# Cached keys in 256-byte pieces, turned in 32 x 32 squares by VectorE instead of in whole blocks by TensorE

## The chip, the cores and the metric

The kernel runs on one core of one Trainium2 chip. The metric is the time of one launch on the device in microseconds (us); the time before is the median of three runs.

## The reference

One step of a 4-layer decoder for 256 prompt tokens and 8 x 8 sample tokens (320 columns in all), width 1024. Each layer has a token mixer (RG-LRU, Mamba-2 SSD, HGRN2, RG-LRU again) and then cross-attention to 256 memory tokens with 4 heads of 256. Prompt tokens attend to keys and values made from a memory input; each of the 8 sample sequences attends to its own cached keys and values, read from HBM: per layer 8 x 256 x 4 x 256 floats of each. All is float32.

```python
def memory_cross_attn(x, mem_k, mem_v, w_q, w_o):
    bsz, L, _ = x.shape
    q = (x @ w_q).reshape(bsz, L, X_HEADS, X_HEAD_DIM)
    s = jnp.einsum('blhd,bmhd->bhlm', q, mem_k.astype(q.dtype)).astype(F32) * (X_HEAD_DIM ** -0.5)
    p = jax.nn.softmax(s, axis=-1).astype(x.dtype)
    o = jnp.einsum('bhlm,bmhd->blhd', p, mem_v.astype(x.dtype)).reshape(bsz, L, D_MODEL)
    return o @ w_o
```

## The kernel before

Activations lie with features on the partitions: a tile is 128 features by 320 token columns, and 8 tiles (`KD`) make the width. The order of the work is written out by hand, one program for each engine, with counting semaphores between them.

**Weights** come through four slots (`raw`, `put`), 1 MB each, all issued by SyncE. ScalarE copies a half of 128 columns to `wh` in a rounded form (`split`, L1720), GpSimd subtracts that to get the rest in `wl` (`low`, L1695), and TensorE makes a projection tile of three sums of 8 matmuls, high by high, high by low, low by high (`project`, L767; L773, L774, L778). The key and value projections of the memory read `raw` as it is (`memory`, L1460, and `values`, L1469).

**The attention stage** on TensorE is in this order: keys of the memory; the 8 query tiles (`project`), each evicted by VectorE (L2936, the query copy) and each bank used again four tiles later; prompt scores (L1543), for which all query copies must be done; then the cached keys; the prompt output (L1573); one sum for values of the next layer's memory; the turned sample probabilities (L1583); sample outputs (L1604); the output projection; more memory values of the next layer, and the sum of the squares of the new residual (`sum_squares`, L800), which the norm ahead of the next mixer waits for.

**Cached keys** come as 16 blocks a layer (sequence and half), each [128 keys x 1024], by one DMA of 512 KB (`cache`, L636 to L647), into a ring of slots (`KB_SLOT`); the 16 value blocks follow through the same ring. Six key blocks (`EARLY`) are issued as soon as the mixer's output has been read, the others between query weights and after. A block must be turned, so that features are on partitions:

```python
for n in range(1, 16):
    turn_cache(n)
    cache_scores(n - 1)
    if n in (5, 6, 11, 12):
        prompt_turn(n // 8, (n - 5) % 6)
```

`turn_cache` is eight TensorE transposes of 128 x 128 into two PSUM banks (L1526); ScalarE evicts one bank (L2194) and VectorE the other (the helper `copy`, L2265) into `at_kbt`, which has two buffers. `cache_scores` (L1529 to L1538) is then eight matmuls, 16 records in the trace, with 32 query columns as weights and 128 keys moving; the four heads use four column groups of the array, 32 wide each. The prompt's softmax runs in the same loop: maxima by VectorE (L2950), exponentials by ScalarE (L2184) into one buffer `at_pp` for both token blocks, scaling by VectorE (L2959), transposes by TensorE (`prompt_turn`, L1554), evictions by VectorE. The scaled memory tiles for the next layer (`memory_norm`, L2391) are VectorE's filling.

Of the kernel before, what the change touches and what calls it, by code (L numbers as in the profile page):

```python
# [26 lines left out]
P = 128  # L27
D = 1024
# [99 lines left out]
def trunk(nc, A, RES):  # L128
    with ExitStack() as ctx:
# [7 lines left out]
        shared = {"lam_abs": ("par_read", 1, 2), "lb_diff": ("par_read", 1, 3), "sd_sel": ("par_read", 1, 4),  # L137
# [186 lines left out]

        w_rg = lambda l: A["rg_w_in"][l]
# [53 lines left out]
        at_kbt = c(2, KD, P)  # L379
# [18 lines left out]
        at_kb += [work[:, 5120:6144], work[:, 0:D], work[:, D:2 * D]]  # L398
        KB_SLOT = [n % CACHED for n in range(28)] + [CACHED, CACHED + 1, CACHED + 2, 28 % CACHED]

        def cached_count(L, n):

            return 16 * (L * KB_SLOT.count(KB_SLOT[n]) + KB_SLOT[:n + 1].count(KB_SLOT[n]))
# [10 lines left out]
        def _(sp):  # L414
# [217 lines left out]
            def attention(layer, stores=None):  # L632

                def cache(n):
# [7 lines left out]
                    elif slot == CACHED:  # L642
                        for h in range(2):
                            sp.wait_ge(*past(f"at_k_out{h}", 32 * (layer + 1)))
                    elif slot > CACHED:
                        sp.wait_ge(*past("at_cs_full", 16 * (layer + 1)))
                    sp.dma_start(at_kb[slot], src).then_inc(S(f"at_kb_in{slot}"), 16)  # L647
# [36 lines left out]
                for n in range(SQUARES, CACHED):  # L684
                    cache(n)
                if layer:
# [17 lines left out]
                for n in [*range(CACHED, 16), 28, *range(16, 28), 29, 30, 31]:  # L704
                    cache(n)
# [26 lines left out]
        def _(pe):  # L732
# [16 lines left out]
            def low(half, j):  # L749
                assert units.n % 2 == half  # L750
                return wl[:, units.n // 2 % SLOTS, j, half * P:(half + 1) * P]
# [56 lines left out]
            def sum_added(n, bank, upto, rest=()):  # L808
# [3 lines left out]
                for k in rest:  # L812
                    pe.wait_ge(*past("sq_ready", n * KD + k + 1))
# [631 lines left out]
            def attention(L):  # L1445
                def memory(n):
# [10 lines left out]
                    for k in range(KD):  # L1457
                        if n == 0:
                            pe.wait_ge(*past("mem_normal", 2 * KD * L + k + 1))
                        mm = pe.matmul(ps[:, n % 4, 0:NMEM], raw[:, block % SLOTS, k, n % 2 * P:(n % 2 + 1) * P], memh[:, k, :],  # L1460
# [58 lines left out]
                def turn_cache(n):  # L1519
                    kb = cached(n)  # L1520
                    for g in range(2):
                        if n:
                            pe.wait_ge(*past(f"at_kbt{g}_ready", seen + n))
                        for j in range(4):
                            c = 4 * g + j
                            mm = pe.transpose(ps[:, 4 + g, j * P:(j + 1) * P], kb[:, c * P:(c + 1) * P], ident[:])  # L1526
                        mm.then_inc(S("at_kb_used" if g else "at_kbt_full"), 1)

                def cache_scores(n):  # L1529
                    b, a = n // 2, n % 2  # L1530
# [7 lines left out]
                    mm.then_inc(S("at_cs_full"), 1)  # L1538
# [8 lines left out]
                def prompt_turn(T, g):  # L1547

                    pe.wait_ge(*past("at_pp_ready", 2 * L + T + 1))
                    if T or g:  # L1550
                        pe.wait_ge(*past("at_ppt_read", 4 * L + 2 * T + g))
                    for h in range(2):
                        for a in range(2):
                            mm = pe.transpose(ps[:, 6, (2 * h + a) * P:(2 * h + a + 1) * P], at_pp[:, 2 * g + h, a * P:(a + 1) * P], ident[:])  # L1554
# [1510 lines left out]
```

## Time and profile before

| What | Value |
|---|---|
| median of 3 runs | 2000.47 us (1999.58 to 2001.61) |
| the profiled execution | 2002.32 us, span 2000.5 us |
| granted TensorE clock, mean | 0.987 |
| busy: PE, DVE, ACT, POOL | 97%, 62%, 46%, 51% of the span |
| DMA | 324.64 MB, mean 162 GB/s |

PE is TensorE, PEld its weight loads, DVE VectorE, ACT ScalarE, POOL GpSimd, SP SyncE (SPq its DMA queue). Records of matmuls overlap, since they are pipelined: from one to the next, starts are to be compared, not durations added. A float32 matmul shows as two records.

### The profile page before, as it was taken

The numbers are of one execution on the slowest core, as the hardware profiler recorded it, in microseconds if no ns is written. First come the engines' busy times: TensorE is split into PE (matmuls) and PEld (weight loads), VectorE is DVE, ScalarE is ACT, GpSimd is POOL, SyncE is SP. The second block draws the span as 40 slices with busy tenths as digits, with TensorE's granted clock in tenths as the row PEclk, the third lists the DMA queues.
The fourth block names the chain that finished last, engine by engine and source line by source line (L and its number), as shares of the span: only waits on it lengthen the run. The fifth ranks groups of instructions, "written<-read, shape, count | busy, mean of one in ns | idle before, by whom it ended". The sixth has DMA issues, their size and how long they took to land.

```text
span 2000.5 us, 35695 instructions
## 1 busy us (share of the span) xinstructions
PE 1946.4 (97%) x13930; PEld 1763.9 (88%) x13930; DVE 1243.0 (62%) x2220; ACT 929.5 (46%) x1555; POOL 1011.8 (51%) x1251
## 2 busy tenths in 40 slices
PE   9999999999999999999999999999999999999997
PEld 7998988798888998797889999998997889999976
DVE  6887434346887778655147877777464157874452
ACT  4767422344655555342354444443243347774333
POOL 5767623126555655150356666665641347776602
PEclk9999999999999999999999999999999999999998
DMA  5444567435444444486353444444586344455860
GB/s 172 141 137 143 160 220 261 167 100 175 130 131 133 139 135 153 124 298 235 116 169 109 131 131 131 144 144 149 161 306 221 130 146 137 139 158 167 286 231 27
DMA packets 332615, 324.64 MB, mean 162 GB/s; under 512 B 19768, under 2 KB 313056, under 8 KB 332448
## 3 DMA queue, kind: packets, MB, share of 16 engines
q1 hardware_dynamic: 330944, 321.49, 50.4%
q8 instruction: 111, 1.82, 0.4%
q10 hardware_dynamic: 1504, 0.87, 0.2%
q14 instruction: 56, 0.46, 0.1%
HBM read 292.16 MB, written 29.61 MB: 161 GB/s over the span
## 4 chain that ended last, share of the span: by engine, by line
PE 61%; DVE 9%; ACT 3%; issue 1%; DMA 1%; POOL 1%; SPq 0%; ACTq 0%; DVEq 0%
PE ps L773 8%; PE ps L774 8%; PE ps L778 8%; PE ps L1460 4%; PE ps L1263 3%; PE ps L1469 2%; PE ps L1526 2%; PE ps L763 2%; DVE work L2550 2%; PE ps L764 2%; PE ps L765 2%; PE ps L890 1%; PE ps L1337 1%; PE ps L1604 1%; PE ps L1543 1%
## 5 line engine op out<-in xcount | busy, mean ns | idle before, releaser
L1695 POOL TENSOR_TENSOR wl<-raw,wh 128x256 fp32r<-128x256 f32 x1216 | 1004.3, 861 | 956.6 <-ACT wh L1720 956.3
L1720 ACT ACTIVATE wh<-raw 128x1024 fp32r<-128x1024 f32 x302 | 309.8, 1053 | 207.9 <-PE ps L778 51.6
L773 PE MATMUL ps<-Hh,wh 128*128 128x320 f32 x1200 | 369.3, 321 | 2.5 <-DVE gate_area L2570 0.9
L774 PE MATMUL ps<-Hl,wh 128*128 128x320 f32 x1200 | 357.3, 311 | 0.0
L773 PEld LDWEIGHTS ps<-Hh,wh 128*128 128x128 f32 x1200 | 227.8, 190 | 10.3 <-DVE gate_area L2570 1.7
L774 PEld LDWEIGHTS ps<-Hl,wh 128*128 128x128 f32 x1200 | 227.9, 190 | 2.2
L2265 DVE TENSOR_SCALAR work<-ps 128x512 f32<-128x512 f32 (+8 forms) x220 | 100.4, 474 | 169.3 <-PE ps L873 39.8
L778 PE MATMUL ps<-Hh,wl 128*128 128x320 f32 x1200 | 200.7, 309 | 0.0
L778 PEld LDWEIGHTS ps<-Hh,wl 128*128 128x128 f32 x1200 | 182.6, 188 | 0.1
L773 PE MATMUL ps<-Oh,wh 128*128 128x320 f32 x512 | 152.2, 310 | 3.7 <-DVE Ol L3011 3.7
L774 PE MATMUL ps<-Ol,wh 128*128 128x320 f32 x512 | 151.1, 308 | 0.0
L763 PE MATMUL ps<-Oh,wh 128*128 128x320 f32 x400 | 126.8, 317 | 1.6 <-DVE gate_area L2570 0.9
L764 PE MATMUL ps<-Ol,wh 128*128 128x320 f32 x400 | 124.1, 310 | 0.0
L765 PE MATMUL ps<-Oh,wl 128*128 128x320 f32 x400 | 124.0, 310 | 0.0
L2322 DVE TENSOR_TENSOR work<-work 128x320 f32<-128x320 f32 x80 | 41.1, 514 | 132.0 <-ACT work L2227 105.8
L1460 PE MATMUL ps<-work,raw 128*128 128x256 f32 x512 | 113.8, 379 | 0.0
L1469 PE MATMUL ps<-raw,work 128*128 128x256 f32 x512 | 113.3, 379 | 0.0
L1469 PEld LDWEIGHTS ps<-raw,work 128*128 128x128 f32 x512 | 96.7, 190 | 13.5
L1460 PEld LDWEIGHTS ps<-work,raw 128*128 128x128 f32 x512 | 96.5, 190 | 13.5
L773 PEld LDWEIGHTS ps<-Oh,wh 128*128 128x128 f32 x512 | 96.0, 187 | 4.7 <-DVE Ol L3011 4.7
L774 PEld LDWEIGHTS ps<-Ol,wh 128*128 128x128 f32 x512 | 95.9, 187 | 0.0
L2194 ACT ACTIVATE work<-ps 128x512 f32<-128x512 f32 x64 | 38.4, 600 | 110.2 <-PE ps L1526 110.2
(442 smaller groups left out, 3923.6 us busy)
## 6 DMA issues: line engine op xcount, KB each, us to landing
raw<-rg_w_in SPq DMA_DIRECT2D x128, 256.0 KB, 3.6
raw<-hg_w_in SPq DMA_DIRECT2D x128, 256.0 KB, 5.0
raw<-ssd_w_in SPq DMA_DIRECT2D x96, 256.0 KB, 4.1
work<-cache_mem_k SPq DMA_DIRECT2D x40, 512.0 KB, 6.7
work<-cache_mem_v SPq DMA_DIRECT2D x40, 512.0 KB, 5.2
raw<-rg_w_out SPq DMA_DIRECT2D x64, 256.0 KB, 3.6
raw<-x_w_k SPq DMA_DIRECT2D x64, 256.0 KB, 3.6
raw<-x_w_v SPq DMA_DIRECT2D x64, 256.0 KB, 3.8
```

The source lines that it names most:

```text
L763: pe.matmul(out, high(*wi), mh, start=start, stop=False)
L764: pe.matmul(out, high(*wi), ml, start=False, stop=False)
L765: return pe.matmul(out, low(*wi), mh, start=False, stop=stop)
L773: pe.matmul(ps[:, bank, 0:n], high(half, k), mh[:, k, 0:n], start=(k == 0), stop=False)
L774: pe.matmul(ps[:, bank, 0:n], high(half, k), ml[:, k, 0:n], start=False, stop=False)
L778: mm = pe.matmul(ps[:, bank, 0:n], low(half, k), mh[:, k, 0:n], start=False, stop=(k == 7))
L1263: mm = pe.matmul(out, x[:, k, t0:t0 + P], w(k), start=(k == 0 and n == 0), stop=(k == KD - 1 and n == 2))
L1460: mm = pe.matmul(ps[:, n % 4, 0:NMEM], raw[:, block % SLOTS, k, n % 2 * P:(n % 2 + 1) * P], memh[:, k, :], start=(k == 0), stop=(k == KD - 1))
L1469: mm = pe.matmul(ps[:, bank, 256 * a:256 * a + 256], memh[:, k, a * P:(a + 1) * P], raw[:, block % SLOTS, k, :], start=(k == 0), stop=(k = ...
L1695: ins = pool.tensor_tensor(out, src, wh[:, parted(n) % HALVES, r:r + 2].bitcast(F32), ALU.subtract)
L1720: act.activation(wh[:, nx.n % HALVES], raw[:, slot, :, half * P:(half + 1) * P], ACT.Copy).then_inc(hi_ready, 1)
L2265: return ts(out, src, 1.0, None, MUL)
```

## The change

The cached keys are not turned by TensorE any more.

- A key block comes by four DMAs, one for each quarter q of the features of a head: 32 partitions get every fourth key, in pieces of 64 floats (256 bytes). VectorE turns the block in place in one instruction, in squares of 32 x 32, reading and writing with a step of two floats (`turn_keys`). Then partition 32q + x holds the features 64q + 2x and 64q + 2x + 1 of each head.
- So the two feature tiles of a head are its even and its odd features. The query weights are split with a step of two (`unit_of`), as `wl` is read (`by_head`), and so are the weights of the memory's keys; the memory keys are put back in order on their way out.
- Scores read the keys from the ring slot itself: the moving operand steps by 256 floats within four keys, then by two.
- 14 blocks are turned in pairs behind the query copies 0 to 6, the last two after the prompt's second scaling. The ring is reordered (`RING`), with two slots more for keys; key loads are issued in other portions.
- The prompt's turned probabilities get three PSUM banks and ScalarE's eviction.
- At the end of the first three layers GpSimd adds squares 1 to 4 to square 0 (`add_squares`), and TensorE sums four tiles instead of eight (`sum_pooled`).

```diff
+        POOLED = 4
-        at_kbt = c(2, KD, P)
+        kb13, kb14 = c(D), c(D)
-        at_kb += [work[:, 5120:6144], work[:, 0:D], work[:, D:2 * D]]
-        KB_SLOT = [n % CACHED for n in range(28)] + [CACHED, CACHED + 1, CACHED + 2, 28 % CACHED]
+        at_kb += [work[:, 5120:6144], kb13, kb14]
+        KEYS = 14
+        RING = [*range(EARLY), *range(SQUARES, CACHED), EARLY, CACHED + 1, CACHED + 2]
+        KB_SLOT = RING + RING[0:2] + RING[2:] + [CACHED] + RING[0:3]
+        def by_head(v, half):
+            return v.rearrange("p (x e) -> p x e", e=2)[:, :, half]
+        def unit_of(v, n):
+            half = n % 2
+            if any(q <= n < q + KD for q in Q_AT):
+                return v.rearrange("p k (x e) -> p k x e", e=2)[:, :, :, half]
+            return v[:, :, half * P:(half + 1) * P]
+        def turned_keys(slot):
+            return at_kb[slot].rearrange("p (r j e) -> p r e j", j=32, e=2)
+        TURN_BANK = (4, 5, 6, 4)
...
@@ SyncE: cache(n) @@
-                    sp.dma_start(at_kb[slot], src).then_inc(S(f"at_kb_in{slot}"), 16)
+                    if n < 16:
+                        keys = src.rearrange("(j a) (h q x) -> q j (a h) x", a=4, h=XH, q=4)
+                        for q in range(4):
+                            to = at_kb[slot][32 * q:32 * q + 32].rearrange("p (r x) -> p r x", r=4 * XH)
+                            sp.dma_start(to, keys[q]).then_inc(S(f"at_kb_in{slot}"), 16)
+                    else:
+                        sp.dma_start(at_kb[slot], src).then_inc(S(f"at_kb_in{slot}"), 16)
@@ SyncE: attention @@
-                for n in range(SQUARES, CACHED):
+                for n in range(EARLY, EARLY + 2):
                     cache(n)
                 if layer:
                     store_keys(0)
                     query(2)
                     query(3)
                     store_keys(1)
+                for n in range(EARLY + 2, EARLY + 5):
+                    cache(n)
                 sp.wait_ge(*past("h_ready", KD * (2 * layer + 2)))
-                for n in range(EARLY, SQUARES):
+                for n in range(EARLY + 5, KEYS):
                     cache(n)
...
-                for n in [*range(CACHED, 16), 28, *range(16, 28), 29, 30, 31]:
+                for n in [28, *range(KEYS, 28), 29, 30, 31]:
@@ TensorE @@
+            def sum_pooled(L, n, bank):
+                pe.wait_ge(*past("sq_pooled", L + 1))
+                pe.matmul(ps[:, bank, 0:NT], ones[:], SQ[:, 0], start=True, stop=False)
+                for k in range(POOLED + 1, KD):
+                    pe.wait_ge(*past("sq_ready", n * KD + k + 1))
+                    mm = pe.matmul(ps[:, bank, 0:NT], ones[:], SQ[:, k], start=False, stop=(k == KD - 1))
+                mm.then_inc(S("ssq_full"), 1)
...
-                def turn_cache(n):
-                    kb = cached(n)
-                    for g in range(2):
-                        if n:
-                            pe.wait_ge(*past(f"at_kbt{g}_ready", seen + n))
-                        for j in range(4):
-                            c = 4 * g + j
-                            mm = pe.transpose(ps[:, 4 + g, j * P:(j + 1) * P], kb[:, c * P:(c + 1) * P], ident[:])
-                        mm.then_inc(S("at_kb_used" if g else "at_kbt_full"), 1)
                 def cache_scores(n):
                     b, a = n // 2, n % 2
-                    pe.wait_ge(*past("at_kbt0_ready", seen + n + 1))
-                    pe.wait_ge(*past("at_kbt1_ready", seen + n + 1))
+                    pe.wait_ge(*past("at_kb_turned", seen + n + 1))
+                    keys = at_kb[KB_SLOT[n]].rearrange("p (a h j e) -> p h e j a", a=4, h=XH, e=2)
...
-                        mm = pe.matmul(ps[rows, 7, at:at + P], at_qz[:, b, c, :], at_kbt[:, n % 2, c, :],
+                        mm = pe.matmul(ps[rows, 7, at:at + P], at_qz[:, b, c, :], keys[:, c // 2, c % 2],
...
-                turn_cache(0)
                 pe.wait_ge(*past("at_qz_ready", L + 1))
-                for n in range(1, 16):
-                    turn_cache(n)
-                    cache_scores(n - 1)
-                    if n in (5, 6, 11, 12):
-                        prompt_turn(n // 8, (n - 5) % 6)
-                cache_scores(15)
+                for n in range(16):
+                    cache_scores(n)
+                    if n in (4, 12):
+                        prompt_turn(n // 8, 0)
+                        prompt_turn(n // 8, 1)
...
-                sum_squares(5 + 4 * L, 7)
+                sum_pooled(L, 5 + 4 * L, 7)
@@ GpSimd @@
+            def add_squares(L):
+                n = 5 + 4 * L
+                for k in range(1, POOLED + 1):
+                    pool.wait_ge(*past("sq_ready", n * KD + k + 1))
+                    if k > 1:
+                        steps.sync()
+                    ins = pool.tensor_tensor(SQ[:, 0], SQ[:, 0], SQ[:, k], ALU.add)
...
             for n in PARTED:
+                if n in MIX_AT[1:]:
+                    add_squares(MIX_AT.index(n) - 1)
                 low(n)
@@ ScalarE: after its query splits @@
-                for n in range(16):
-                    act.wait_ge(*past("at_kbt_full", seen + n + 1))
-                    if n >= 2:
-                        act.wait_ge(*past("at_cs_full", seen + n - 1))
-                    act.activation(at_kbt[:, n % 2, 0:4, :], ps[:, 4, :].rearrange("p (c m) -> p c m", c=4), ACT.Copy).then_inc(S("at_kbt0_ready"), 1)
-                    if n in (1, 7):
-                        prompt_exp(n // 7)
+                prompt_exp(0)
+                prompt_exp(1)
+                for T in range(2):
+                    for g in range(2):
+                        prompt_turned(T, g)
@@ VectorE @@
+                def turn_keys(n):
+                    slot = KB_SLOT[n]
+                    wait(f"at_kb_in{slot}", cached_count(L, n))
+                    dve.transpose(turned_keys(slot), turned_keys(slot)).then_inc(S("at_kb_turned"), 1)
                 for t in range(KD):
                     dve.wait_ge(used, Q_AT[L] + t + 1)
                     ts(at_q[:, t], ps[:, t % 4, 0:NT], 256.0 ** -0.5, None, MUL).then_inc(S("at_q_ready"), 1)
+                    if t < KEYS // 2:
+                        turn_keys(2 * t)
+                        turn_keys(2 * t + 1)
...
                 prompt_max(0)
-                for n in range(16):
...
+                prompt_scale(0)
+                prompt_max(1)
+                if L < DEPTH - 1:
+                    memory_norm(L + 1, range(0, 4))
+                prompt_scale(1)
+                for n in range(KEYS, 16):
+                    turn_keys(n)
+                if L < DEPTH - 1:
+                    memory_norm(L + 1, range(4, KD))
```

## Rows read from the trace of the kernel before

**Rows 1.** The page, part 1, TensorE alone: busy us, share of the span, instructions.
```profile
PE 1946.4 (97%) x13930; PEld 1763.9 (88%) x13930; DVE 1243.0 (62%) x2220; ACT 929.5 (46%) x1555; POOL 1011.8 (51%) x1251
```

**Rows 2.** Costliest groups by line: transposes of cached keys; busy us, mean ns, idle before.
```profile
L1526 PE MATMUL ps<-ident,work 128*128 128x128 f32 x320 | 44.5, 278 | 4.5 <-DVE work L2265 2.2 <-ACT work L2194 1.4
```

**Rows 3.** Timeline, second layer, prompt scores to prompt output; start us, us, engine, line.
```profile
905.41 7.17 PE L1543 MATMUL ps<-work 128*128 128x256 f32 x32 [0.58 <-DVE work L2936]
...
909.16 1.23 DVE L2950 TENSOR_REDUCE smallc<-ps 128x4 f32<-128x1024 f32 x1 [3.15 <-PE ps L1543]
...
912.42 1.04 PE L1526 MATMUL ps<-ident,work 128*128 128x128 f32 x8
...
914.82 0.65 PE L1536 MATMUL ps<-work 128*32 128x128 f32 x16
...
914.95 0.47 ACT L2184 ACTIVATE work<-ps,smallc 128x256 f32<-128x256 f32 x1
...
915.40 1.42 PE L1526 MATMUL ps<-ident,work 128*128 128x128 f32 x8
...
920.35 1.14 DVE L2959 TENSOR_SCALAR work<-work,smallc 128x256 f32<-128x256 f32 x4
...
942.29 0.65 PE L1536 MATMUL ps<-work 128*32 128x128 f32 x16 [0.30 <-DVE work L2265]
...
942.87 7.17 PE L1573 MATMUL ps<-work 128*128 128x256 f32 x32
```

**Rows 4.** Groups by line and form, VectorE: a one-input reduction and a scan.
```profile
L2950 DVE TENSOR_REDUCE smallc<-ps 128x4 f32<-128x1024 f32 x8 | 9.8, 1220 | 10.8 <-PE ps L1543 10.8
...
L2454 DVE TENSOR_TENSOR_SCAN work<-work 128x320 f32<-128x320 f32 x32 | 27.0, 884 | 0.6
```

**Rows 5.** Timeline, VectorE: first and last query copies, first layer, then second.
```profile
303.89 0.49 DVE L2936 TENSOR_SCALAR work<-ps 128x320 f32<-128x320 f32 x1 [0.69 <-PE ps L778]
...
328.52 0.49 DVE L2936 TENSOR_SCALAR work<-ps 128x320 f32<-128x320 f32 x1 [3.03 <-PE ps L778]
...
885.72 0.82 DVE L2936 TENSOR_SCALAR work<-ps 128x320 f32<-128x320 f32 x2
...
904.86 0.49 DVE L2936 TENSOR_SCALAR work<-ps 128x320 f32<-128x320 f32 x1 [3.03 <-PE ps L778]
```

**Rows 6.** Timeline, second layer: early keys, query weights behind, ScalarE's split of these.
```profile
846.47 3.71 SPq L647 DMA_DIRECT2D work<-cache_mem_k  x5
...
853.68 1.92 SPq L425 DMA_DIRECT2D raw<-x_w_q  x4
...
866.22 1.99 ACT L1720 ACTIVATE wh<-raw 128x1024 fp32r<-128x1024 f32 x2
```

**Rows 7.** One window of 10 us: busy of PE, PEld, DVE, ACT, POOL; clock, DMA share, GB/s.
```profile
860.00:870.00 10.00, 10.00 (x51) 8.72 (x50) 6.48 (x11) 5.33 (x11) 2.65 (x4) 1.00 1.05 387
```

**Rows 8.** DMA issues: count, KB each, median us to landing.
```profile
work<-ssd_w_in SPq DMA_DIRECT2D x1, 128.0 KB, 2.5
```

**Rows 9.** Timeline: 16 weight loads with 8-column matmuls, and what follows them.
```profile
1398.96 1.95 PE L1337 MATMUL ps<-work 128*128 128x8 f32 x16
...
1400.76 0.58 PE L1309 MATMUL ps<-work 128*128 128x128 f32 x2
```

**Rows 10.** Timeline, end of the second layer, squares; then GpSimd's group from the page.
```profile
1002.33 0.47 ACT L2155 ACTIVATE work<-X 128x320 f32<-128x320 f32 x1 [1.48 <-DVE X L2314]
...
1009.98 4.47 PE L800 MATMUL ps<-work,ones 128*128 128x320 f32 x16
...
1014.28 7.07 PE L1469 MATMUL ps<-raw,work 128*128 128x256 f32 x32
...
L1695 POOL TENSOR_TENSOR wl<-raw,wh 128x256 fp32r<-128x256 f32 x1216 | 1004.3, 861 | 956.6 <-ACT wh L1720 956.3
```

**Rows 11.** Timeline, second layer, value matmuls, also in four column groups.
```profile
958.63 2.34 PE L1604 MATMUL ps<-cache_area,work 128*32 128x256 f32 x40
...
960.79 1.91 PE L1604 MATMUL ps<-work 128*32 128x256 f32 x32
```

More of the change, by code:

```diff
@@ L397, in trunk @@
         CACHED = len(at_kb)
-        at_kb += [work[:, 5120:6144], work[:, 0:D], work[:, D:2 * D]]
-        KB_SLOT = [n % CACHED for n in range(28)] + [CACHED, CACHED + 1, CACHED + 2, 28 % CACHED]
+        at_kb += [work[:, 5120:6144], kb13, kb14]
+        KEYS = 14
+        RING = [*range(EARLY), *range(SQUARES, CACHED), EARLY, CACHED + 1, CACHED + 2]
+        KB_SLOT = RING + RING[0:2] + RING[2:] + [CACHED] + RING[0:3]
         def cached_count(L, n):
-            return 16 * (L * KB_SLOT.count(KB_SLOT[n]) + KB_SLOT[:n + 1].count(KB_SLOT[n]))
+            landings = [64 if m < 16 else 16 for m in range(32)]
+            same = [m for m in range(32) if KB_SLOT[m] == KB_SLOT[n]]
+            return L * sum(landings[m] for m in same) + sum(landings[m] for m in same if m <= n)
+        def by_head(v, half):
[8 more added lines that the diff above has]
+        TURN_BANK = (4, 5, 6, 4)
         at_m = smallc[:, 288:352].rearrange("p (a b) -> p a b", b=8)
@@ L750, in low @@
                 assert units.n % 2 == half
+                if any(q <= units.n < q + KD for q in Q_AT):
+                    return by_head(wl[:, units.n // 2 % SLOTS, j, :], half)
                 return wl[:, units.n // 2 % SLOTS, j, half * P:(half + 1) * P]
@@ L1459, in memory @@
                             pe.wait_ge(*past("mem_normal", 2 * KD * L + k + 1))
-                        mm = pe.matmul(ps[:, n % 4, 0:NMEM], raw[:, block % SLOTS, k, n % 2 * P:(n % 2 + 1) * P], memh[:, k, :],
+                        mm = pe.matmul(ps[:, n % 4, 0:NMEM], by_head(raw[:, block % SLOTS, k, :], n % 2), memh[:, k, :],
                                        start=(k == 0), stop=(k == KD - 1))
@@ L1549, in prompt_turn @@
                     pe.wait_ge(*past("at_pp_ready", 2 * L + T + 1))
-                    if T or g:
-                        pe.wait_ge(*past("at_ppt_read", 4 * L + 2 * T + g))
+                    if T and g:
+                        pe.wait_ge(*past("at_ppt_read", 4 * L + 1))
                     for h in range(2):
                         for a in range(2):
-                            mm = pe.transpose(ps[:, 6, (2 * h + a) * P:(2 * h + a + 1) * P], at_pp[:, 2 * g + h, a * P:(a + 1) * P], ident[:])
+                            mm = pe.transpose(ps[:, TURN_BANK[2 * T + g], (2 * h + a) * P:(2 * h + a + 1) * P], at_pp[:, 2 * g + h, a * P:(a + 1) * P], ident[:])
                     mm.then_inc(S("at_ppt_full"), 1)
@@ L1576, in attention @@
                 if L < DEPTH - 1:
-                    pe.wait_ge(*past("at_kbt1_ready", seen + 16))
                     pe.wait_ge(*past("mem_normal", 2 * KD * (L + 1)))
@@ L1586, in attention @@
                     values(5, 1)
-                pe.wait_ge(*past("at_kbt0_ready", seen + 16))
-                pe.wait_ge(*past("at_kbt1_ready", seen + 16))
                 pe.wait_ge(*past("at_pt_ready", L + 1))
@@ L1688, in low @@
             def low(n):
-                slot, half = n // 2 % SLOTS, n % 2
+                slot = n // 2 % SLOTS
                 pool.wait_ge(hi_ready, parted(n + 1))
                 for r in range(0, 8, 2):
-                    src = raw[:, slot, r:r + 2, half * P:(half + 1) * P]
-                    out = wl[:, slot, r:r + 2, half * P:(half + 1) * P]
+                    src, out = unit_of(raw[:, slot, r:r + 2, :], n), unit_of(wl[:, slot, r:r + 2, :], n)
                     ins = pool.tensor_tensor(out, src, wh[:, parted(n) % HALVES, r:r + 2].bitcast(F32), ALU.subtract)
@@ L1700, in _ @@
                 pool.tensor_copy(wh[:, n], raw[:, 0, :, n * P:(n + 1) * P]).then_inc(hi_ready, 1)
+            def add_squares(L):
[5 more added lines that the diff above has]
+                    ins = pool.tensor_tensor(SQ[:, 0], SQ[:, 0], SQ[:, k], ALU.add)
+                    if k < POOLED:
+                        steps.did(ins)
+                    else:
+                        ins.then_inc(S("sq_pooled"), 1)
             for n in PARTED:
+                if n in MIX_AT[1:]:
+                    add_squares(MIX_AT.index(n) - 1)
                 low(n)
@@ L1715, in split @@
                     act.wait_ge(hi_ready, 2)
-                slot, half = n // 2 % SLOTS, n % 2
+                slot = n // 2 % SLOTS
                 act.wait_ge(landed[slot], 64 * (n // 8 + 1))
@@ L1719, in split @@
                     act.wait_ge(used, PARTED[nx.n - HALVES] + 1)
[L1720 removed]
+                act.activation(wh[:, nx.n % HALVES], unit_of(raw[:, slot], n), ACT.Copy).then_inc(hi_ready, 1)
                 nx.n += 1
@@ L2989, in attention @@
                 ts(at_m[:, 5, 0:2], at_m[:, 5, 0:2], -1.0, None, MUL).then_inc(S("at_ms_ready"), 1)
+                did(dve.memset(at_kt, 0.0))
                 wait("at_es_ready", L + 1)
```

34 lines of the change are left out of this document (8 added, 26 removed).

## The prediction

> **What bounds the kernel now.** I read the page first: TensorE is busy 97% of the span [rows 1], so what comes off TensorE's own line of work comes off the time, unless a wait takes its place. Next the groups by line: the turning of the cached keys (L1526) and the scores (L1536) make a short, dense stretch, and the turning shows waits for both evicting engines [rows 2]. Then the timeline of one attention stage, the second layer's, whose pattern the other three repeat. Prompt scores end at about 912.42, where the first key block is turned; the prompt output begins at 942.87 [rows 3]. These 30.45 us hold 16 blocks of: eight transposes, two evictions (ScalarE, VectorE), one score group of 16 records. Transposes come 0.11 us apart ((1.04 - 0.27)/7, the 0.27 being one record's own length [rows 2, 3]); a score group takes 0.58 (914.82 to 915.40). So 16 x (0.88 + 0.58) and four prompt turns of 0.44 make 25.1 us; the other 5.3 are TensorE waiting for an eviction.
>
> **The change part by part.** *Transposes and evictions go.* TensorE then has 16 x 0.58 + 4 x 0.44 = 11.0 us in place of 30.45. It starts where it did if queries and zero-padded queries are ready, so the prompt output would begin at 923.4: 19.4 us gained a layer, 78 in four.
>
> Is something else late by then? First block of the prompt softmax: maximum 909.16 to 910.6, four exponentials at about 0.5 to 912.6, scaling 1.14 and a reciprocal to 914.0 [rows 3]; TensorE wants it after score group 4, at 915.3: in time. Its two turns end at 916.2, and the second block's exponentials wait for them (one buffer): 918.2, scaled 919.6, wanted after group 12 at 920.7: in time by 1 us. Keys 14 and 15 reuse the slots of keys 0 and 1, so their eight DMAs are issued from 913 to about 917; VectorE turns them after that scaling, 919.6 to 922.2 at the price below; group 15 is reached at 922.8. Thin cover, but cover: without it each us late there is a us of the layer. Behind these two instructions on VectorE wait four memory tiles and the sample maximum, needed some 7 us later.
>
> *VectorE turns 14 blocks between the query copies.* The trace has no such instruction. Ends: a one-input reduction of 1024 columns takes 1.22 us; at the scan's 884 ns for 320 columns, 1024 would take 2.83 [rows 4]. I take 1.3, close to the former, since this too has one input and 1024 columns, with a little for both sides stepping by two floats. The room: from the first query copy to the last are 24.6 us in the first layer and 19.1 in the second [rows 5] (the third and fourth like the second); seven copies at 0.45 precede the last, so 14 turns may take 21.5 and 16.0. At 1.3 they take 18.2: free in the first layer, 2.2 us late in the other three, 6.6 in all. What waits behind them: the last query copy, for which the prompt scores wait. Free at 1.14 or less.
>
> *Keys in 256-byte pieces.* 16 issues a layer become 64. SyncE's six early keys took 4.3 us (846.47 to 850.8); 24 issues at the 0.48 of the 256 KB weight issues behind them end at 858, so the first query weights are issued 4 us later than 853.68 [rows 6]. ScalarE splits the first of them at 866.22 [rows 6], which leaves 6 us to land: covered, barely. DMA engines are full in this stretch (share 1.05, 387 GB/s [rows 7]); at that rate a key block takes 1.35 us and 14 take 19. Bounds for small pieces: nothing extra (128 KB in 128-byte pieces landed in 2.5 us [rows 8]) up to that DMA's own rate, 2.5 x 4 = 10 us a block, if blocks went one by one. I take a cost hidden: the eight blocks after the first six are asked for later than before and are wanted only at VectorE's pace, up to 902. If pieces came late, VectorE would stop at its wait, with the query copies behind it.
>
> *Values.* Keys 14 and 15 and 16 value blocks now move in one go, 18 x 1.35 = 24 us from about 913. The last value group would be reached 27 us after that in the last layer and 31 in the others, where TensorE still has memory values to work on. At the full rate that costs nothing, at a rate a fourth lower 5 us in the last layer; I take 2.
>
> *Even and odd columns.* Weights are loaded with a step of two floats. A load of 128 columns costs 0.112 us alone (16 in 1.80 [rows 9]); a query matmul comes every 0.147 (3.52 us between query copies, 24 matmuls). A load at half speed (0.224) would cost 0.077 x 64 x 4 = 20 us in the low parts and 4 in the key projections. I take 0, the row for contiguous loads being the only one; The splits of the query weights step too, a unit per 3.52 us: ScalarE takes 1.0 [rows 6] and has room; GpSimd's four subtractions are 3.4 at the mean of 861 ns [rows 10], so a tenth more would cost 0.3 us in each of 32 units, 9 in all. I take 0 here as well, since that mean holds its slowest stretches.
>
> *Squares pooled.* The sum of eight squares runs 4.3 us (1009.98 to 1014.28), directly on the way to the next mixer's norm; four remain, 2.15 us, three times: 6.4. GpSimd's four additions (0.86 for 256 columns, about 1.08 for 320) follow squares that come 0.86 apart from 1002.33, done by 1008.1 of 1009.98 [rows 10]; at twice that price the gain is gone.
>
> Sum: 78 + 6.4 - 6.6 - 2 = 76 us. The profiled execution took 2002.3 us around a span of 2000.5; its runs' median is 2000.5, so 1.8 us lie around the span and the spread of the runs is 2. From the median: 1925.
>
> **The rivals.** *The strided score operand is slow.* Each of the four column groups reads keys 1 KB apart from one element to the next. For contiguous operands four run at once: 40 value records of 256 columns in 2.16 us, 54 ns each [rows 11], which is 27 ns for 128. If steps cost the concurrency, 16 records at 0.107 take 1.72 us, not 0.58: 18.2 us a layer, 73 in all, and the time is 1998; half that loss gives 1961, a quarter 1943. Beyond 1.75 us a group it is slower than before. The Trainium skill, SBUF — State Buffer, "Door 1: The DMA port swizzle", speaks for this rival: memory is read in lines of 16 bytes, and an operand that goes to a new line at each element pays, by an amount not given for TensorE. By that rule the weights' step of two floats, two in a line, stays free. No row here has either step.
>
> *VectorE's turns are slow.* This one ends on the other side. With a price t, the lateness is (14t - 21.5) + 3(14t - 16.0), and keys 14 and 15 add 4(2t - 3.2): at 1.8 us the time is about 1950, at the scan's rate (2.83) about 2017; from about 2.6 on the kernel is slower. For it: both sides step. Against: one input, no recurrence. The Trainium skill, Vector Engine (DVE) Microarchitecture Reference, "5.2 Measured stream behaviour on trn2", has streams at full rate only in adjacent pairs of words and up to 2.5 ns a column otherwise. By that rule a turn would take, as an estimate, between 1.4 and 2.6 us; the rows above bound it without the page.
>
> *Pieces land late.* If a key block cost two to three times 1.35 us of DMA time, 14 blocks would bring 19 to 38 us more into the 55 us from 847 to 902, where the queue is full at first. With half of it absorbed later in the stretch, the query copies of three layers come some 7 to 20 us late: about 1946 to 1985. For it: the full window [rows 7]. Against: the small pieces that the trace has [rows 8].
>
> **How the numbers follow.** The sum as made, near 1925: 0.47, with own range 1908 (turns at 1.1, scores at 0.43 and then bound by the softmax, values free) to 1940. Scores partly slowed, 1940 to 1980: 0.15; concurrency lost, near 1998: 0.08. Turns of 1.6 to 2.25 us, 1938 to 1980: 0.15; slower turns: 0.07. Late pieces: 0.05. Steps in weights or splits, 1934 to 1949: 0.03. A difference under 0.2% (4 us) can't be told from none. Faster: 0.47 + 0.15 + 0.15 + 0.05 + 0.03 and 0.01 of the slowest turns, 0.86; the same, 0.04, from the two cases that cancel the gain; slower 0.10. The range runs from 1908 to 1980: past the main case it takes the partial ones, and leaves out lost concurrency and slow turns.
>
> **What would show it.** Right: no transposes of keys, prompt output 17 us or so after the first prompt scores instead of 37.5; VectorE's new instruction at 1.2 to 1.4 us; score groups 0.45 to 0.6 us apart; sums of squares of 2.15 us. Wrong: score groups above 1 us; the last query copy more than 5 us after its projection, with VectorE busy (turns) or waiting on a key DMA (pieces); projections with more than 3.6 us between copies (weights). Late work elsewhere, say output weights behind the longer key queue, would be outside all this.

## The result and the profile after

The changed kernel takes 1983.80 us (1980.37 to 1993.77, 8 runs) against 2000.57 (1998.45 to 2004.66, 8 runs): ratio 0.9924, interval 0.9908 to 0.994. It is faster by 17 us where 76 were forecast, and the time lies above the range of 1908 to 1980. The profiled execution took 1991.39 us around a span of 1989.6, one of the longer of the eight, so the trace has to account for 11 us.

The page of the changed kernel, parts 1, 3, 5 and 6 (part 3: packets, MB, share of 16 engines' span; part 6: count, KB each, median us to landing):

```profile
PE 1914.5 (96%) x13394; PEld 1747.9 (88%) x13394; DVE 1273.3 (64%) x2204; ACT 901.8 (45%) x1507; POOL 1022.6 (51%) x1263
...
q1 hardware_dynamic: 456896, 321.51, 56.4%
...
L1717 POOL TENSOR_TENSOR wl<-raw,wh 128x256 fp32r<-128x256 f32 x1216 | 1003.6, 861 | 877.3 <-ACT wh L1756 877.3
...
work<-cache_mem_k SPq DMA_DIRECT2D x160, 128.0 KB, 4.3
work<-cache_mem_v SPq DMA_DIRECT2D x40, 512.0 KB, 10.2
```

TensorE lost 32 us of busy time [rows 1] but the span only 11: it waits more. The stages show where. All times are starts, in us, the first query copy's on VectorE and the others on TensorE; the stage begins with its first matmul for the memory's keys.

| Layer | stage to first query copy, before / after | stage to prompt scores, before / after | prompt scores to prompt output, before / after |
|---|---|---|---|
| 1 | 62.1 / 64.1 | 87.2 / 90.3 | 37.5 / 26.6 |
| 2 | 41.5 / 51.9 | 61.1 / 70.9 | 37.5 / 25.5 |
| 3 | 40.4 / 51.5 | 59.4 / 70.5 | 37.5 / 26.8 |
| 4 | 41.0 / 53.9 | 59.6 / 72.9 | 37.2 / 26.8 |

The last column gains 43.8 us, the one before it loses 37.3, and everything else together gains 4.5: 11.0. So two things are to be explained: why the prompt scores start late, and why the stretch behind them shrank by 11 us a layer instead of 19.4.

*Late prompt scores.* SyncE's queue in the second layer, to be held against [rows 6] (the stage begins at 834.24 here, at 844.27 there):

```profile
836.44 15.84 SPq L670 DMA_DIRECT2D work<-cache_mem_k  x20
852.33 2.90 SPq L670 DMA_DIRECT2D gate_area<-cache_mem_k  x4
855.27 2.24 SPq L446 DMA_DIRECT2D raw<-x_w_q  x4
...
876.78 0.67 SPq L685 DMA_DIRECT2D out_mk<-work  x1
```

24 issues of key pieces take 18.8 us, 0.78 each, and the first query weights are issued 21.0 us into the stage where it was 9.4. Everything behind them moves too, the stores of the memory's keys (out_mk) among them. VectorE, in the same stretch:

```profile
883.41 0.69 DVE L2302 TENSOR_SCALAR work<-ps 128x512 f32<-128x512 f32 x1 [7.74 <-DMA out_mk<-work]
884.47 1.76 DVE L2975 MEMSET work<- 128x2048 f32 x1 [0.38 <-issue]
886.15 0.43 DVE L2978 TENSOR_SCALAR work<-ps 128x320 f32<-128x320 f32 x1
886.50 2.36 DVE L2972 STREAM_TRANSPOSE work<-work 128x1024 f32<-128x1024 f32 x2
...
904.68 0.45 DVE L2978 TENSOR_SCALAR work<-ps 128x320 f32<-128x320 f32 x1
```

It waits 7.74 us for a store to land before it may copy the last memory keys; only then come the zeroing and the first query copy. The kernel before has the same chain:

```profile
882.97 0.69 DVE L2265 TENSOR_SCALAR work<-ps 128x512 f32<-128x512 f32 x1 [4.70 <-DMA out_mk<-work]
```

There this copy starts 38.7 us into the stage, in the changed kernel 49.2. From the first query copy on, the changed kernel's copies and turns follow each other without a pause, two turns in 2.36 us, and the last copy ends 18.98 us after the first began (before, 19.6 [rows 5]). So the turns fit the room; the whole row of them starts 10 us late.

*The stretch behind.* TensorE in the same layer [rows 3], then two windows (columns as in [rows 7]):

```profile
905.19 8.56 PE L1571 MATMUL ps<-work 128*128 128x256 f32 x32 [2.59 <-DVE work L2978]
913.68 4.75 PE L1564 MATMUL ps<-work 128*32 128x128 f32 x80
918.37 1.09 PE L1582 MATMUL ps<-ident,work 128*128 128x128 f32 x8
...
920.28 4.78 PE L1564 MATMUL ps<-cache_area,work 128*32 128x128 f32 x80
924.77 2.09 PE L1564 MATMUL ps<-work 128*32 128x128 f32 x32
...
930.70 7.17 PE L1599 MATMUL ps<-work 128*128 128x256 f32 x32
```

```profile
840.00:845.00 5.00, 5.00 (x25) 4.54 (x24) 3.66 (x9) 2.34 (x6) 0.00 (x0) 1.00 1.37 173
...
905.20:913.70 8.50, 8.50 (x35) 7.01 (x35) 2.30 (x6) 3.60 (x9) 5.52 (x8) 0.83 0.98 323
```

The turning is gone, but five score groups take 4.49 us (920.28 to 924.77): 0.90 each. And the prompt scores themselves, 7.0 us before, now take 8.5 (9.85 and 9.75 in the layers behind): TensorE had stood idle for 2.59 us, and in part of the next stretch its granted clock is the lower of its two levels, 1.2 instead of 2.4 GHz, 0.83 on average. The first window has the key pieces nearly alone on the DMA engines: they are full (share 1.37) at 173 GB/s, where [rows 7] moves 387.

### The profile page after: what moved, and what is told of

Its sections match the earlier page's. It is cut to its first block, busy times and chain, and to the rows that moved or that the text cites. A ratio compares the mean times of both kernels' runs of the same rounds, so it can differ in the third digit from the quotient of the medians.

```text
span 1989.6 us, 34528 instructions
## 1 busy us (share of the span) xinstructions
PE 1914.5 (96%) x13394; PEld 1747.9 (88%) x13394; DVE 1273.3 (64%) x2204; ACT 901.8 (45%) x1507; POOL 1022.6 (51%) x1263
## 3 DMA queue, kind: packets, MB, share of 16 engines
q1 hardware_dynamic: 456896, 321.51, 56.4%
## 4 chain that ended last, share of the span: by engine, by line
PE 53%; DVE 11%; ACT 4%; SPq 4%; issue 2%; DMA 2%; POOL 1%; ACTq 0%; DVEq 0%
PE ps L802 7%; PE ps L803 6%; PE ps L807 6%; PE ps L1301 4%; SPq L670 2%; PE ps L1564 2%; PE ps L1507 2%; PE ps L792 2%; PE ps L793 2%; PE ps L794 2%; DVE work L2587 2%; PE ps L1571 1%; ACT wh L1756 1%; PE ps L1375 1%; DVE work L2972 1%
## 5 line engine op out<-in xcount | busy, mean ns | idle before, releaser
L802 PE MATMUL ps<-Oh,wh 128*128 128x320 f32 x512 | 156.6, 318 | 8.2 <-DVE Ol L3046 3.7
L2302 DVE TENSOR_SCALAR work<-ps 128x64 f32<-128x64 f32 (+7 forms) x140 | 45.5, 352 | 139.8 <-DMA out_mk<-work 43.8
L792 PE MATMUL ps<-Oh,wh 128*128 128x320 f32 x400 | 126.6, 316 | 2.0 <-DVE gate_area L2607 0.9
L794 PE MATMUL ps<-Oh,wl 128*128 128x320 f32 x400 | 123.8, 310 | 0.0
L807 PE MATMUL ps<-Oh,wl 128*128 128x320 f32 x512 | 87.5, 314 | 0.0
```

The lines of the kernel that those rows point to most:

```text
L792: pe.matmul(out, high(*wi), mh, start=start, stop=False)
L794: return pe.matmul(out, low(*wi), mh, start=False, stop=stop)
L802: pe.matmul(ps[:, bank, 0:n], high(half, k), mh[:, k, 0:n], start=(k == 0), stop=False)
L807: mm = pe.matmul(ps[:, bank, 0:n], low(half, k), mh[:, k, 0:n], start=False, stop=(k == 7))
L2302: return ts(out, src, 1.0, None, MUL)
```

## The experiments

Two causes were suspected for the late start: VectorE's turns between the query copies (the turn theory), or the key pieces in the DMA queue (the queue theory). For the long score groups: the strided operand. Ratios are to the kernel before, run on the same chip.

**Whole key blocks (e1).** The edit, in the key load:

```diff
-    for q in range(4):
-        to = at_kb[slot][32 * q:32 * q + 32].rearrange("p (r x) -> p r x", r=4 * XH)
-        sp.dma_start(to, keys[q])
+    sp.dma_start(at_kb[slot], src)
```

> Leaves out the right arrangement of the keys: each key block comes as one load of 512 KB with rows of 4 KB, so VectorE turns squares that do not belong together; all else is as in the changed kernel. Queue theory (the 256-byte pieces hold up the DMA queue, so query weights and the store of the keys come late, and VectorE's first query copy starts 52 us after the stage's first memory matmul where it was 41): the first copy returns to about 41 us, the prompt scores to about 60 to 62 us after the first memory matmul in layers 2 to 4 (they stand at 71 to 73), 9 to 12 us a layer, and with the half clock behind the waits some 35 to 45 us in all: about 1940 to 1950. Turn theory (VectorE's 14 turns between the copies hold the prompt scores): at most 5 us in all, about 1980.

Measured: 1942.63 us, ratio 0.9702 (0.9684 to 0.972). Turns, copies and scores are as they were, so 41 us of the missing time come from the way the keys are loaded. First query copy 41.5 us into the second layer's stage, prompt scores at 61.3, the stretch behind them 24.2. A window in which key blocks move:

```profile
827.00:835.00 8.00, 6.49 (x30) 5.46 (x30) 5.45 (x13) 1.87 (x6) 0.00 (x0) 1.00 0.99 361
```

361 GB/s, twice the rate of the pieces. Queue 1 on the page:

```profile
q1 hardware_dynamic: 330944, 321.49, 50.7%
```

The turn theory falls.

**Four issues, but rows of 4 KB (e2).**

```diff
-    to = at_kb[slot][32 * q:32 * q + 32].rearrange("p (r x) -> p r x", r=4 * XH)
-    sp.dma_start(to, keys[q])
+    rows32 = slice(32 * q, 32 * q + 32)
+    sp.dma_start(at_kb[slot][rows32], src[rows32])
```

> Leaves out the right arrangement of the keys: each block still comes by four loads of 128 KB, each for 32 partitions, but with rows of 4 KB instead of pieces of 256 bytes. If the size of the pieces is what holds the queue, this is as good as whole loads: 1940 to 1948, prompt scores 59 to 62 us after the first memory matmul. If the number of issues is, SyncE still takes 17 to 19 us for the 24 early ones and the prompt scores come at 67 to 70: 1965 to 1980.

Measured: 1960.34 us, 0.9802 (0.9772 to 0.9832), between the two. SyncE, second layer (the stage begins at 825.2):

```profile
827.35 9.22 SPq L669 DMA_DIRECT2D work<-cache_mem_k  x20
836.62 1.81 SPq L669 DMA_DIRECT2D gate_area<-cache_mem_k  x4
838.47 1.97 SPq L446 DMA_DIRECT2D raw<-x_w_q  x4
```

24 issues take 11.1 us, 0.46 each, and the query weights are issued 13.3 us into the stage, 3.9 later than before. So four loads of 32 partitions in place of one of 128 cost 18 us of the time (1942.6 to 1960.3), the size of the pieces 23 more (to 1983.8). The 18 us are not shown to be the issues' alone: from 829 to 836 us these loads move 269 GB/s with the DMA engines full (share 1.02), less than the 361 of whole blocks, and no run separates the two. Part of them is the clock: the prompt scores, again behind a wait, take 8.7 to 10.1 us in the last three layers where e1 has 7.1.

**Adjacent floats for the scores (e3).**

```diff
-    at_qz[:, b, c, :], keys[:, c // 2, c % 2]
+    at_qz[:, b, c, :], at_kb[KB_SLOT[n]][:, c * P:(c + 1) * P]
```

> Leaves out the right order of the keys: the scores read 128 adjacent floats of the ring slot instead of the strided operand; all else as in the changed kernel. If the strided operand is what makes a score group take 0.9 us, groups take 0.58, the stretch from the first score to the prompt output shrinks from 17.0 to about 13.5 (then the last two turned keys and the softmax hold it), 2 to 4 us a layer, 8 to 15 us in all: about 1970 to 1976. If it is something else about these matmuls (the ring slot, 32 weight columns), groups stay at 0.9 and the time at 1982 to 1985.

Measured: 1974.43 us, 0.9856 (0.9833 to 0.9879).

```profile
905.63 2.39 PE L1563 MATMUL ps<-work 128*32 128x128 f32 x80
907.96 1.09 PE L1581 MATMUL ps<-ident,work 128*128 128x128 f32 x8
...
917.16 0.64 PE L1563 MATMUL ps<-work 128*32 128x128 f32 x16 [1.90 <-DVE work L2971]
```

Five groups in 2.33 us (905.63 to 907.96), 0.47 each with the start of the first, and 0.44 as the median of all; the last group then waits for turned block 15, as expected.

**Runs of 32 keys (e5, e7).** The steps of 1 KB become three of 127, the rest are two floats. The order has to be put right elsewhere: in one run by loading the value rows in that order (e5), in another where ScalarE writes the exponentials (e7).

```diff
-    keys = at_kb[KB_SLOT[n]].rearrange("p (a h j e) -> p h e j a", a=4, h=XH, e=2)
+    keys = at_kb[KB_SLOT[n]].rearrange("p (a h j e) -> p h e a j", a=4, h=XH, e=2)
 e5, values
-    sp.dma_start(at_kb[slot], src)
+    sp.dma_start(at_kb[slot], src.rearrange("(j a) d -> a j d", a=4))
 e7, exponentials
-    act.activation(at_p[:, hb, :], ps[:, 7, 256 * hb:256 * hb + 256], ACT.Exp
+    act.activation(at_p[:, hb, :].rearrange("p (n j a) -> p n a j", n=2, a=4),
+        ps[:, 7, 256 * hb:256 * hb + 256].rearrange("p (n a j) -> p n a j", n=2, a=4), ACT.Exp
```

> The scores read each block in four runs of 32 keys, with a step of two floats inside a run, so only three of 128 steps go 1 KB; the probabilities come out in that order, and the value blocks are loaded with their rows in the same order, still 4 KB a row. If the 1 KB steps cost, groups take 0.58 to 0.65 us and the time falls as with adjacent floats, by 8 to 15 us. If any step costs as much, groups stay at 0.9 and nothing changes (1982 to 1985).

> Four runs of 32 keys for the scores again (three steps of 1 KB, else two floats), but the order is put right where ScalarE writes the exponentials; the value loads are those of the changed kernel. Step theory (the 1 KB steps cost 0.43 us a group): groups of 0.47 us, the last two turned keys then hold the loop, and the time falls by 8 to 13 us against the changed kernel: 1970 to 1977. If the gain came only with wrong data order, no change: 1982 to 1986.

Measured: 2212.64 us, 1.1045 (1.1013 to 1.1077), and 1973.80 us, 0.9865 (0.9847 to 0.9882). The median score group takes 0.46 us in the first and 0.47 in the second, whose first five (2.45 us in all) are:

```profile
904.80 2.52 PE L1564 MATMUL ps<-work 128*32 128x128 f32 x80
907.25 1.09 PE L1582 MATMUL ps<-ident,work 128*128 128x128 f32 x8
```

So the steps of 1 KB are what doubles a group; steps of two floats, with the three jumps that are left, cost 5 to 7%. The first kernel's time is far outside its expectation, but its loss has nothing to do with scores: every value block lands 5.0 us behind the one before (see the last section).

**Both suspects out (e6)**, the edits of e1 and e3 together:

> Leaves out the right arrangement and order of the keys: whole 512 KB loads and adjacent floats for the scores, together. If these two are the whole shortfall of the sum that gave 1925, the stretch from first score to prompt output goes to 11 to 12.5 us in every layer and the time to 1918 to 1927. If something else holds that stretch (the prompt's softmax, the last two turned keys), it stays at 14 us or more and the time at 1930 to 1940.

Measured: 1918.66 us, 0.9591 (0.9566 to 0.9616), the stretch from first score group to prompt output 9.8 to 11.0 us. Without these two costs the time comes out 6 us below the sum that gave 1925: the four stretches take 41.5 us where 44 were counted, and the prompt scores come 0.7 us late in all, where 6.6 were counted. The two causes are not additive: adjacent floats give 9 us alone (e3, where waits for turned keys and for the prompt's scaling take the place of the long groups) and 24 on top of whole loads (1942.63 to 1918.66).

**Small turns (e4)**, of 64 columns:

```diff
-    dve.transpose(turned_keys(slot), turned_keys(slot))
+    dve.transpose(turned_keys(slot)[:, 0:1], turned_keys(slot)[:, 0:1])
```

> Leaves out most of the turning: each turn covers 64 of 1024 columns, so the scores read keys that are mostly not turned; loads, waits and order as in the changed kernel. Queue theory: VectorE's first query copy is still at 52 us after the first memory matmul, the last four projections then run at TensorE's own 3.5 us each, so the prompt scores come at 66 instead of 71 to 73: 4 to 6 us a layer with the clock, 16 to 24 in all: 1960 to 1968. Turn theory: the first copy stays, but all of the lateness goes, 10 us in each of three layers and 3 in the first: 1940 to 1950.

Measured: 1973.65 us, 0.9861 (0.9839 to 0.9882). Second layer: first copy still 50.2 us into the stage, prompt scores at 65.7 instead of 70.9 (65.9 and 71.2 in the two layers behind, where 70.5 and 72.9 stood). That is the queue theory's picture; the gain is smaller than it gave, because ScalarE now waits for late output weights ahead of the softmax (the second layer's first exponential is at 904.93, 1.2 us after the first score group), and the stretch from first score group to prompt output grew from 17.0 to 19.5 us to 18.7 to 21.7 in three layers.

**Moving the work (e8, e9, e11).** Three orders of the changed kernel with the key order of e7:

```diff
 e8, SyncE (behind it query(1), cache(4), store_keys(0), query(2), cache(5), query(3), store_keys(1), blocks 6 to 13)
-    for n in range(EARLY):
+    for n in range(3 if layer else EARLY):
         cache(n)
     query(0)
+    cache(3)
 e8, VectorE (blocks 10 to 13 behind the last copy)
-    if t < KEYS // 2:
-        turn_keys(2 * t)
-        turn_keys(2 * t + 1)
+    if 2 <= t < KD - 1:
+        turn_keys(2 * t - 4)
+        turn_keys(2 * t - 3)
 e9, SyncE, ahead of the output weights
+    for n in [KEYS, KEYS + 1, 28, *range(16, 28)]:
+        cache(n)
 e9, ScalarE: no output weights split before the sample outputs
-    stage_end[0] = O_AT[L] + 8
+    stage_end[0] = Q_AT[L] + KD
 e9, TensorE
-    if n in (4, 12):
+    if n in (5, 13):
```

e9 issues two early key blocks where e8 issues three, and scales the prompt's probabilities ahead of turning block 13; e11 is SyncE as in e8 and the other engines as in e9.

> The order of e7, and the work moved so that the pieces have time: SyncE issues three key blocks, then query weights and stores as they come free, keys between and behind; VectorE turns blocks 0 to 9 behind query copies 2 to 6 and blocks 10 to 13 behind the last copy; ScalarE splits the first output weights behind the prompt's softmax. Queue theory: the first query copy returns to 41 to 43 us after the first memory matmul and the prompt scores to 60 to 63, no wait of over 2 us before them, so the clock stays up: 9 us a layer and 3 to 7 of clock in three layers, beside e7's gain: 1930 to 1945. If the transfers of the pieces are too slow whatever the order, the scores wait for turned keys instead (more than 3 us in each of three layers) and the time is 1950 to 1965.

> As e8, but key blocks 14 and 15 and twelve values are issued ahead of the output weights, VectorE does the prompt's scaling before turning block 13, TensorE turns the prompt's probabilities one group later, and ScalarE splits output weights only after the first sample outputs. If the stage is bound by where the waits fall, the stretch from first score to prompt output goes from e8's 21 us to 11 to 14, and the time to 1940 to 1955. If it is bound by the key transfers as a whole (16 blocks at 3.3 us of all DMA engines are 53 us a layer), what the loop gains comes back as waits for values or output weights, and the time stays at 1960 to 1970.

> SyncE's order of e8 (output weights before blocks 14, 15 and the values), with the order of e9 on VectorE, TensorE and ScalarE. The waits of 8 to 10 us for the prompt's scaling in e8 go, but blocks 14 and 15 still land 85 to 88 us after the first memory matmul, so the prompt output of layers 2 to 4 cannot come before 89: if the key transfers are the bound, a gain of 5 to 10 us on e8 at most, from the first layer and the clock: 1958 to 1966. If the order was the bound, the stretch from first score to prompt output falls to 12 to 14 us and the time below 1950.

Measured: 1968.54 us, 0.9836 (0.9805 to 0.9866); 1973.78, 0.9861 (0.9835 to 0.9886); 1974.82, 0.9866 (0.9847 to 0.9884). All three beat both kernels, but that is the key order's gain: e7, which has it without the moves, takes 1973.80, so e8 gains 5 us and e9 and e11 nothing. They end at nearly the same time, whatever the order, and e11, which was to be 5 to 10 us faster than e8, is 6 slower. e8 has its prompt scores at 61.3 and 59.9 us in layers 2 and 3, and pays behind them. First the cause in e8 (TensorE, ScalarE), then what took its place in e11 (VectorE):

```profile
910.78 1.97 PE L1583 MATMUL ps<-ident,work 128*128 128x128 f32 x8 [8.45 <-DVE work L3007]
```

```profile
903.79 2.00 ACT L1757 ACTIVATE wh<-raw 128x1024 fp32r<-128x1024 f32 x2 [24.59 <-DMA raw<-x_w_o]
```

```profile
918.28 1.25 DVE L2977 STREAM_TRANSPOSE work<-work 128x1024 f32<-128x1024 f32 x1 [8.96 <-DMA work<-cache_mem_k]
```

In e8 ScalarE waits for output weights that queue behind the keys, and the softmax waits for ScalarE; in e11 block 14 itself is late by the same amount; in e9 the stretch from first score to prompt output falls to 12 to 14 us, as was expected of a better order, but the sample outputs wait for values (the longest wait 3.4 us in the second layer, 12.2 in the fourth) and take 12.8 to 24.2 us a layer where they took 7.6. e8's expectation gave 1950 to 1965 if the transfers are too slow whatever the order. That is the case that came, a little above its bound, though the long wait was for output weights behind the keys and not, as it had said, for turned keys.

**The last two blocks whole (e12)**, on e11:

```diff
-    if n < 16:
+    if n < KEYS:
         keys = src.rearrange("(j a) (h q x) -> q j (a h) x", a=4, h=XH, q=4)
```

> e11 with blocks 14 and 15 loaded whole; this leaves out the right arrangement of those two blocks. Transfers as the bound: these two then land about 8 us earlier, the prompt output comes at 79 to 82 us after the first memory matmul, and the values behind them start earlier too: 5 to 9 us a layer against e11, 20 to 35 in all: 1925 to 1945. If the order was the bound, within 5 us of e11.

Measured: 1962.82 us, 0.9797 (0.9778 to 0.9816): 12 us better than e11, not 20 to 35. The prompt output of layers 2 to 4 comes 85.8 to 89.0 us into the stage, against 89.6 to 92.7. The direction is that of the transfers; the blocks still stand in the queue behind the pieces of the others.

**Pooled squares alone (e10)**, in the kernel before, with the changed kernel's `sum_pooled` and `add_squares`:

```diff
-    sum_squares(5 + 4 * L, 7)
+    sum_pooled(L, 5 + 4 * L, 7)
```

> The kernel before with the pooled squares alone: GpSimd's four additions and the sum of four tiles, keys as before. By the sum of the prediction: three sums of 2.15 us instead of 4.3, 6.4 us in all: 1993 to 1995. If the additions come too late or slow VectorE's residual enough to hold the sum, no change: 1999 to 2002.

Measured: 2000.00 us (12 runs), 0.9995 (0.9981 to 1.0008). A gain of 6.4 us would be 0.9968, outside the interval.

## Why the prediction was wrong, step by step

- *Transposes and evictions go.* Right in kind; 30.45 us became 19.5, 17.0, 17.0 and 17.0 instead of 11.0. Of the missing 26.6 us, 16 x 4 x (0.90 - 0.58) = 20 are the score groups, a term taken from [rows 3] although the operand was new. The rival "the strided score operand" came true in part, at less than a third of its price (0.32 us a group of 1.14). The Trainium skill, SBUF — State Buffer, "Door 1: The DMA port swizzle", has an operand pay when each element lies in a new line of 16 bytes; by that rule 1 KB steps pay and steps of two floats do not, and the runs agree within the 7%. The 0.58 was too high for adjacent floats (0.44), one of the reasons why e6 undercuts the sum.
- *VectorE turns 14 blocks.* Right: 1.22 us each where 1.3 were taken, and they fit; in e1, with the loads out of the way, the prompt scores come 0.2 us later than before in each layer, so the 6.6 us counted for the turns were nearly nothing. (The estimate of 1.4 to 2.6 us from the Trainium skill, Vector Engine (DVE) Microarchitecture Reference, "5.2 Measured stream behaviour on trn2", was too high; the measurement decides.)
- *Keys in 256-byte pieces.* This step failed. "24 issues at the 0.48 of the 256 KB weight issues behind them end at 858, so the first query weights are issued 4 us later": e2 shows that figure (3.9) for four issues with long rows, but with the pieces an issue takes 0.78 and the delay is 11.6. "I take a cost hidden": the pieces move at 173 GB/s where whole rows move at 361, so a block takes more than twice the DMA time. Queue 1 of the two pages says the same: 56.4% of 1989.6 us against 50.7% of 1937.1, 140 us more for 64 blocks, 2.2 us a block. The full window [rows 7] was read and then not used: a queue that is full has no room in which to hide twice the time. The rival "pieces land late" named the cause, the place and the size (7 to 20 us in three layers; measured 9.8 to 13.3) and got a chance of 0.05. It did not name the wait: VectorE was to stop for keys, with the query copies behind them. The Trainium skill, DMA: Bandwidth & Descriptors, "Specifications", asks for 512 bytes or more for line rate, and the trace agrees. Its section "Why small descriptors are slow (HBM only)" works out an overhead of 27% for 256 bytes, from the first of two causes; the loss here is larger, 52% against whole blocks (173 GB/s for 361) and 36% against e2's loads of the same shape (269).
- *A wait behind the wait.* The sum spoke of query weights alone. What set VectorE's first query copy was a store of memory keys further back in the same queue, behind the query weights, in the kernel before as in the changed one. None of the signs named for being wrong showed: score groups took 0.90 us where the sign was above 1, and the last query copy of layers 2 to 4 came 2.1 to 3.7 us after its projection where the sign was 5, since the lateness stood ahead of the first copy.
- *TensorE's clock.* No term: prompt scores behind a wait took 8.5 to 9.85 us instead of 7.0, 7.2 us in all.
- *Values, even and odd columns.* Right at about nothing: the value groups take 7.6 us in every layer, before and after (2 us were taken), query matmuls in the first layer still come 3.5 us a tile, GpSimd's mean is 861 ns as before [rows 10].
- *Squares pooled.* The sums are 2.15 us as forecast:

```profile
997.81 0.70 PE L849 MATMUL ps<-work,ones 128*128 128x320 f32 x2
998.35 1.78 PE L852 MATMUL ps<-work,ones 128*128 128x320 f32 x6
999.96 7.07 PE L1507 MATMUL ps<-raw,work 128*128 128x256 f32 x32
```

but alone they are worth less than 6.4. In the profiled execution of e10 TensorE is 2.15 us further ahead behind each of the three sums, and loses it again: 1.1 us ahead of the first sum, then 0.3, 2.1 and 3.2 in the mixers behind the three, in the second of them with stretches of half clock that lie elsewhere than before, in the third with none. Whether the pooling brings these about or chance does, no run here tells.

Put together: 76 less 26.6 (groups and waits in the loop), 7.2 (clock) and 30.7 (37.3 us of lateness where 6.6 were counted) is 11.5, against 11 in the profiled execution. That it closes so well is in part luck, since the 76 hold 6.4 for the squares, which e10 does not show. Two rivals came true at once, and the forecast had each of them alone.

## What to carry to other kernels

When a load changes its shape, price the piece as well as the issue, and where the DMA window is already full add the extra time to whatever is queued behind, stores included, before any of it is called hidden. Reordering only chose which transfer was late (e8, e9, e11 end within 7 us of each other); what helped was moving bytes in longer rows (e1, e12), which no run did with all keys in their right arrangement. An operand's order costs little at steps of two floats (0.47 against 0.44 us a group) and doubles the group when each element is 1 KB or more from the last (0.90), so put the reordering where a result is written anyway.

## What the runs showed that was not expected

- *A load over few engines.* In e5 the value load's outermost dimension is 4 (runs of 32 rows). TensorE in the second layer, then a window:

```profile
1007.64 1.08 PE L1628 MATMUL ps<-cache_area,work 128*32 128x256 f32 x8 [4.35 <-DMA cache_area<-cache_mem_v]
1012.64 1.08 PE L1628 MATMUL ps<-cache_area,work 128*32 128x256 f32 x8 [3.91 <-DMA cache_area<-cache_mem_v]
```

```profile
1008.00:1038.00 30.00, 6.47 (x52) 1.21 (x48) 0.00 (x0) 0.38 (x1) 0.00 (x0) 0.50 0.26 105
```

512 KB every 5.0 us at 105 GB/s, with a DMA share of 0.26: some four of 16 engines. The Trainium skill, DMA: Bandwidth & Descriptors, "Why a DMA increments its semaphore by 16 and not by 1", lets the slowest dimension of the two patterns decide over how many engines a load is spread; the trace agrees.

- *VectorE beside GpSimd.* The prompt's scaling, four instructions, takes 1.14 us [rows 3]; in the changed kernel's first layer, beside GpSimd's subtractions, 2.93:

```profile
344.27 2.93 DVE L3004 TENSOR_SCALAR work<-work,smallc 128x256 f32<-128x256 f32 x4
```

```profile
341.34 5.72 POOL L1717 TENSOR_TENSOR wl<-raw,wh 128x256 fp32r<-128x256 f32 x8 [19.75 <-ACT wh L1756]
```

TensorE waits 2.36 us for that scaling, which is why the first layer's stretch behind the prompt scores is 19.5 us and not 17.0. It is no single case: in the 14 traces, the 96 scalings that meet no GpSimd instruction take 1.14 to 1.15 us, the 12 that run beside it throughout 2.9 to 3.0, and four that overlap it in part lie between. VectorE's turns are not slowed: in the changed kernel those beside GpSimd take 1.20 to 1.23 us, the others 1.20 to 1.25.

- *The clock behind short waits.* Of the ten idle stretches of 2 to 5 us that TensorE has in the changed kernel's trace, nine are followed by a granted clock of half for a few us (0.83 over the 8.5 us shown above), and one of 2.21 us is not. In the profiled executions the mean granted clock fell from 0.987 to 0.978.
